# Dense projection beside the prompt's sparse attention: turns of four matmuls in place of single ones

### What does this kernel compute?

```python
def trunk_layer(x, mem_kv, lp, st, past_len):
    u = rms_norm(x, lp['norm_g'][0])
    nq, nkv, ngate, sz, sxbc, sdt, dqkv, mg = split_in(u @ lp['w_in'])   # mg: merge gates, 3 * 1024 columns
    ...
    # per block of 128 queries: compressed, selected and sliding-window branches
    s = jnp.einsum('bnqgrd,bnkgd->bngrqk', q, k) * (q.shape[-1] ** -0.5)
    e = jnp.exp(s - jnp.max(s, axis=-1, keepdims=True))
    p = e / jnp.sum(e, axis=-1, keepdims=True)
    o = jnp.einsum('bngrqk,bnkgd->bnqgrd', p, v)
    ...
```

### What does the change do?

The dense lane gets a number `turn`. Before, each of the eight matmuls of a unit was a step of its own in the common order, and the engines that copy and store a unit counted eight steps for it. Now a step is `turn` matmuls, so with `turn=4` a unit has two steps, and the 36 units 72 steps spread over the same stage. Only the lane in the stage of the prompt's sparse attention passes 4; the other four keep 1, which is the order of before.

```diff
-    def lane(self, n_units, on_act=(0,), ready=None, settle=True):
+    def lane(self, n_units, on_act=(0,), ready=None, settle=True, turn=1):
...
-                    if k < DK - 1:
+                    if k < DK - 1 and (k + 1) % turn == 0:
                         yield
                 mm.then_inc(self.product, 1)
                 yield
 
         def copy_out(eng, copy, sides):
             for u in range(lo, hi):
-                for _ in range(DK - 1):
+                for _ in range(DK // turn - 1):
                     yield
...
                 if u > lo:
                     self.store(sp, u - 1)
-                for _ in range(DK):
+                for _ in range(DK // turn):
                     yield
...
-        return Lane(DK * n_units, pe_program, act_program, dve_program, None, sp_program)
+        return Lane(DK // turn * n_units, pe_program, act_program, dve_program, None, sp_program)
...
             with Stage(nc, "nsap") as own:
-                together(nc, (dense.lane(36), 0, 1), (nsa_prompt_lane(nc, own, ins, proj, kc_T, vc, oa_T, ident), 0.08, 0.92),
+                together(nc, (dense.lane(36, turn=4), 0, 1), (nsa_prompt_lane(nc, own, ins, proj, kc_T, vc, oa_T, ident), 0.08, 0.92),
                          (branch_weights_lane(nc, own, proj, o_dil, lse, gates), 0.3, 0.3),
                          (copies_lane(kept + moves, moved), 0, 1))
```

### What does the profiler show before the change?

One profiled execution on the slowest core, in us unless ns is written; L12 is line 12 of the kernel. 1 busy time (PEld: TensorE's weight loads), 2 busy tenths in 40 slices (PEclk: granted clock), 3 DMA queues, 4 the chain that ended last, 5 costly groups with the idle time before them and its releaser, 6 DMA issues. The chain is left out here.

```text
span 3141.0 us, 42970 instructions
## 1 busy us (share of the span) xinstructions
PE 2918.1 (93%) x15234; PEld 2006.5 (64%) x15234; DVE 1244.7 (40%) x2937; ACT 631.2 (20%) x1523; POOL 465.4 (15%) x349
## 2 busy tenths in 40 slices
PE   7999999998999788889999799998799999989998
PEld 5777777765666555456666566555588888864443
DVE  3111123233542567246666334233465655640000
ACT  2101100001222243134444211244211111110000
POOL 0000000003320333100000100011223333310100
PEclk8999999999999899989999899899899999999999
DMA  7544264426972542541111453300233334322110
GB/s 175 114 99 94 48 189 142 129 86 180 274 228 73 170 128 74 173 128 39 37 41 48 154 169 138 110 34 27 84 115 126 127 113 140 103 86 99 37 38 23
DMA packets 339366, 345.05 MB, mean 110 GB/s; under 512 B 61177, under 2 KB 310201, under 8 KB 337806
## 3 DMA queue, kind: packets, MB, share of 16 engines
q1 hardware_dynamic: 299458, 262.80, 29.1%
q10 hardware_dynamic: 39734, 79.98, 7.6%
HBM read 289.37 MB, written 110.01 MB: 127 GB/s over the span
## 5 line engine op out<-in xcount | busy, mean ns | idle before, releaser
L284 PE MATMUL d_ps<-d_w,mixer_u_T 128*128 128x288 f32 (+2 forms) x2048 | 585.5, 433 | 16.1 <-PEq L145 10.3
L284 PEld LDWEIGHTS d_ps<-d_w,mixer_u_T 128*128 128x128 f32 x2048 | 382.8, 194 | 157.0 <-issue 39.9
L288 PE MATMUL d_ps<-mixer_u_T,d_w 128*128 128x352 f32 x1152 | 402.6, 488 | 27.0 <-ACT d_ob L308 17.5
L2978 PE MATMUL down_ps<-down_w,feed_g_T 128*128 128x512 f32 x704 | 305.2, 596 | 8.4 <-DMA down_w<-ffn_w_down 8.4
L288 PEld LDWEIGHTS d_ps<-mixer_u_T,d_w 128*128 128x128 f32 x1152 | 212.2, 198 | 151.8 <-issue 70.6
L2978 PEld LDWEIGHTS down_ps<-down_w,feed_g_T 128*128 128x128 f32 x704 | 134.5, 191 | 177.5 <-issue 168.3
L3188 PE MATMUL ffn_ps<-up_u_T,up_up_w 128*128 128x264 f32 x704 | 164.6, 393 | 3.8 <-DMA ffn_state<-state_ffn_conv 3.8
L3188 PE MATMUL ffn_ps<-ffn_T,up_up_w 128*128 128x264 f32 x704 | 163.8, 386 | 0.0
L3188 PE MATMUL ffn_ps<-up_u_T,ffn_S 128*128 128x264 f32 x704 | 163.8, 386 | 0.0
L308 DVE COPY d_ob<-d_ps 128x288 f32<-128x288 f32 (+3 forms) x144 | 66.4, 462 | 244.2 <-PE d_ps L284 164.4
L3188 PEld LDWEIGHTS ffn_ps<-up_u_T,up_up_w 128*128 128x128 f32 x704 | 133.4, 192 | 26.9 <-issue 4.2
(11 more groups left out here) (493 smaller groups left out, 3740.5 us busy)
## 6 DMA issues: line engine op xcount, KB each, us to landing
out_dil_sample<-cache_dil_w ACTq DMA_DIRECT2D x10, 3264.0 KB
up_up_w<-ffn_w_up SPq DMA_DIRECT2D x44, 512.0 KB, 5.2
cmp_rows<-cache_nsa_kv SPq DMA_DIRECT2D x128, 128.0 KB
graw<-d_ob SPq DMA_DIRECT2D x72, 176.0 KB
mix_gate<-graw SPq DMA_DIRECT2D x24, 528.0 KB, 6.1
dils_qb<-proj SPq DMA_DIRECT2D x24, 512.0 KB, 7.3
d_w<-w_in SPq DMA_DIRECT2D x24, 512.0 KB, 5.6
ssd_x<-proj SPq DMA_DIRECT2D x29, 384.0 KB, 4.9
```

The lines of the kernel that those rows point to most:

```text
L284: mm = pe.matmul(self.ps[u % 2][0:rows, 0:cols], self.u_T[:, k, r0:r0 + rows], self.view(i)[:, k, :], start=(k == 0), stop=(k == DK - 1))
L288: mm = pe.matmul(self.ps[u % 2][:, 0:cols], self.view(i)[:, k, x, :], self.u_T[:, k, c * third:(c + 1) * third], start=(k == 0), stop=(k = ...
L2978: mm = pe.matmul(ps[i % ring][:, 512 * h:512 * (h + 1)], lhs_T[:, k, r0:r0 + m], w[:, k, 512 * h:512 * (h + 1)], start=(k == 0), stop=(k = ...
```

### How fast was the old version?

| what | value |
|---|---|
| time, median of 3 runs | 3142.71 us (3140.87 to 3143.19) |
| span of the profiled execution (no other time of it is given) | 3141.0 us |
| TensorE matmul busy, whole span | 2918.1 us, 93% |
| VectorE, ScalarE, GpSimd busy | 1244.7 us (40%), 631.2 us (20%), 465.4 us (15%) |
| gate matmuls beside the prompt's attention and behind other stages (L288), whole span | 1152 records, 402.6 us, 488 ns each |

### What was predicted before the run?

TensorE was taken to bound the sparse attention stage; 6 us saved on switches against 5 us of lost cover made -1 us, so 3141.5 us, range 3129 to 3155.

### Did it help?

The edit cost 0.72% of the run time.

The changed kernel took 3166.47 us (median, 3160.88 to 3173.03) beside 3142.95 us before; the ratio is 1.0072 with a 95% interval of 1.0054 to 1.0089, so it is slower by some 23 us. The span of its profiled execution is 3159.1 us.

What follows compares the result with a forecast made beforehand.

Steps and rivals of the forecast that it cites:

- TensorE bounds the stage: In the prompt's sparse attention stage, TensorE was taken as the limit: busy 97% from 1400 us on, at full clock.
- 55 fewer switches at 0.11 us, 6 us saved: On TensorE, some 127 dense stretches become 72; each dropped switch between dense and attention work saves about 0.11 us.
- Where the wait at a start was long, covered and uncovered starts cancel: At attention-step starts with long waits for scaled probabilities, half lose 1.29 us of cover, half get double; net nothing.
- Where it was near zero, 0.3 us lost per step, 5 us in all: At attention-step starts with near-zero wait, missing cover costs 0.3 us on average, some 16 x 0.3 us; judged from two waits.
- The start of a step is the only place that needs cover: Unsaid in the forecast: its sum counted lost cover only where an attention step's transposes wait for VectorE's scaling, some 5 us.
- No copy is removed, so copies do not matter: The forecast said no arithmetic, byte or copy is removed, only TensorE's alternation changes; its sum held no term for copies.
- The strongest way to the other side: Uncovered attention-step starts wait 1.2 us at 16 boundaries, nothing returns elsewhere: 19 us lost against 6 gained, 3156 us.

### Why was the prediction wrong?

The forecast was 3141.5 us, between 3129 and 3155: a saving of 6 us, from fewer switches of TensorE between dense and attention work, against a loss of 5 us, from dense matmuls missing as cover at starts of attention steps. The kernel took 3166.47 us, slower by 0.72%, and the stage that was changed grew from 467.6 to 490.6 us.

The main cause is missing cover on TensorE, at two kinds of hand-over and not at one. With two dense matmuls behind nearly every attention turn, VectorE has 1.29 us more to bias scores and scale probabilities before TensorE needs them. With four behind about every second turn, the other turns follow each other directly, and TensorE waited 19.9 us for scaled probabilities (6.6 before) and 14.2 us for biased scores (6.7 before). The second cause is the copies of the dense results out of PSUM, which now hold up VectorE and ScalarE. With these copies, and the stores behind them, moved one dense turn later and nothing else changed the stage fell to 481.3 us: 9.3 of the 23.0 us are theirs. The other 13.7 us stay with the order on TensorE, mostly as waits: 8.0 us more for scores than before the change and 4.0 us more at starts.

Other runs bear this out. With the copies one dense turn later each time, the same 72 turns of four made the stage 473.8 us where they were placed right before the attention steps and 502.5 us where they were placed only inside the steps. Turns of two gave the 467.6 us of before.

The steps that failed are the two hand-overs that the sum put at nothing, the scores and the copies; the saving is a third, smaller one.

- *TensorE bounds the stage.* Right: 97% busy before at the full clock, and its work did not change.
- *55 fewer switches at 0.11 us, 6 us saved.* The price was right for the dense matmuls: eight records take 2.48 us to the next group, two groups of four 2 x 1.29 us. But it is one side of the switch only. From the first score to the end of the stage, dense stretches fell from 111 to 60. Read from start to next start and without waits, the dense matmuls then took 152.7 in place of 158.0 us, but transposes, scores and products 242.5 in place of 237.7 us, so 0.5 us was left. Two reasons are seen: eight records of transposes take 0.97 us behind dense matmuls and 1.02 us directly behind products with the values, and a group with a wait behind it overlaps with no next one (sixteen records of products take 1.09 in place of 1.02 us). Some was lost to the clock too: one group of eight dense records behind a wait of 1.47 us took 3.79 in place of 2.63 us, at a granted clock of 0.69.
- *Where the wait at a start was long, covered and uncovered starts cancel.* Right: the four starts that waited 1.44 or 1.45 us, 5.8 us together, now wait 0.26, 2.83, 2.83 and 0.26 us, 6.2 us together.
- *Where it was near zero, 0.3 us lost per step, 5 us in all.* About right in size for missing cover alone, and by luck. The other starts had waited 0.8 us in two places; with the copies moved later they waited 4.4 us in four, which is 3.6 us more, but in four waits of 0.6 to 1.4 us and not as a little at each of 16. Of 13 uncovered starts seven did not wait at all. In the changed kernel the same starts wait 13.7 us in eight places; the difference is the copies.
- *The start of a step is the only place that needs cover.* This was in the sum without being said, and it failed: scores wait as well, until VectorE has finished with the bank. That was worth 7.5 us. Its row stood among the waits before the change with 6.7 us, 4.4 of it at one of the first scores, where 3.3 us are left; the others grew from 2.3 us in five places to 10.9 us in seventeen.
- *No copy is removed, so copies do not matter.* Also tacit, and it failed: the copy of a dense unit now comes in one turn with four matmuls. In four places it stands ahead of the scaling in VectorE's order and waits 2.1 to 2.2 us for these matmuls; the starts behind it waited 1.71, 1.95, 2.36 and 1.71 us, and none of them waits with the copies one dense turn later. Where no copy stands ahead of a scaling there is nothing to gain: with the turns right before the steps, later copies brought nothing (473.8 against 470.7 us).
- *The strongest way to the other side* named uncovered starts, 19 us, and 3156 us in all. Starts did lose 13.3 us, but 9.3 us of that by the copies, which it lacked, as it lacked the scores.

Why neither placing beat the pairs is seen in the two waits for VectorE. Turns of four right before the starts leave 1.0 us of wait for probabilities and 16.9 us for scores; turns inside the steps leave 37.5 and 6.6 us; pairs behind each attention turn leave 6.6 and 6.7 us. Groups of four covered one or the other.

### What carries over to other kernels?

Filler work beside a chain that goes back and forth between engines is worth what it covers, at each hand-over: before coarsening it, list every hand-over of the chain with its slack, also those that do not wait now, and set one filler's length against the slack. Here 0.11 us per saved switch stood against up to 1.4 us per uncovered hand-over. And look at what moves along with the filler: its copies stand in other engines' queues, and a copy put in one turn with a longer group holds up whatever is queued behind it, here for 9.3 of the 23.0 us. A placing that mends the loss need not tell which of the two it mended: move the filler and its copies in separate runs.

### What did the hardware show beside that?

A wait of two microseconds was also followed by a lower clock. With the turns of four only inside the steps, TensorE stood still for 2.27 us until 1488.05 us; then the granted clock was 0.50, the 1.2 GHz level, for some 6 us:

```profile
1488.05:1490.00 1.95, 1.95 (x8) 1.51 (x10) 0.38 (x1) 1.25 (x4) 0.00 (x0) 0.50 0.03 8
1490.00:1494.00 4.00, 4.00 (x9) 1.55 (x6) 1.62 (x5) 1.90 (x4) 0.00 (x0) 0.50 0.00 1
1494.00:1498.00 4.00, 4.00 (x26) 2.26 (x25) 1.12 (x3) 2.09 (x3) 0.00 (x0) 0.99 0.00 0
```

The six transposes behind that wait took 1.46 us; behind a wait of 2.83 us at 1577.43 us in the same run six took 0.87 us, so not every such wait has this price. Over that whole stage the granted clock was 0.94, against 0.97 before the change, and TensorE's busy time was 445.0 us against 434.7 us in the changed kernel, with the same 2912 records.
